# Expert rows added into one row per token in DRAM, with the routing weights folded into the gated products

## What was changed

DRAM now holds one row per token. Every scatter adds its rows to what lies there, and waits for the scatter before it to have landed. The weight of each slot is computed by the same one-hot matmul, which gets 128 columns instead of 66, and is multiplied into the second gating pass in place of the constant 0.5 (the factor is 0.5 times the weight). The matrices that this matmul reads now lie where the first buffer of normalised rows was, so the clearing of that buffer by GpSimd waits for the matmul. The index tables are made behind the gating of expert 0. At the end one row per token is read back and added plainly; the diagonal matrices and their matmuls are gone, and the one-hot matrices of the last two experts carry no weights. Four clears replace eight. The overflow branch is changed alike; its hunks are left out below.

```diff
--- before
+++ after
@@ -88,7 +88,7 @@
         arena = ctx.enter_context(nc.sbuf_tensor("arena", [P, ARENA], FP))
         PS = ctx.enter_context(nc.psum_tensor("PS", [P, 8, 512], FP))
 
-        y_d = nc.dram_tensor("y_rows", (2 * T * 2, 512), FP).ap()
+        y_d = nc.dram_tensor("y_rows", (T * 2, 512), FP).ap()
         hn2_d = nc.dram_tensor("hn2_rows", (T, D), FP).ap()
 
         top = [0]
@@ -252,8 +252,11 @@
         start = keep(64)
         big2 = arr(512)
         OR = view(MID + D, 512)
-        AB = view(MID + D + 512, 8 * (NE + 2))
-        OR_over, AB_over = view(MID + 1536, 512), view(MID + 768, 128)
+        AB = view(SC, 8 * 2 * NE)
+        OR_over, AB_over = view(MID + 1536, 512), view(MID + 768, 256)
+        w_tab = view(MEAN, NE)
+        w_over = view(MEAN + NE, 16)
+        w_now = view(MEAN + NE + 16, 1)
         ends = view(MID + D, 16 * NE, "p (b e) -> p b e", b=16)
         prod_over = view(PRM + 8, 256, "p (i e) -> p i e", i=NT)
         slots_of = view(PRM + 8, 256)
@@ -279,16 +282,14 @@
         hid = [view(MID + 256 * i, 256) for i in range(2)]
         hT = [view(MID + 512 + 256 * i, 256, "p (b g s) -> p b g s", b=2, g=2) for i in range(2)]
         ysb = [view(MID + D + 512 * i, 512) for i in range(2)]
-        C_SLOT, Y_SLOTS, F_SLOT, OVER_SLOTS = 182 % NSLOTS, (183 % NSLOTS, 184 % NSLOTS), 185 % NSLOTS, (190 % NSLOTS, 191 % NSLOTS, 189 % NSLOTS)
+        C_SLOT, Y_SLOT, F_SLOT, OVER_SLOTS = 182 % NSLOTS, 183 % NSLOTS, 185 % NSLOTS, (190 % NSLOTS, 191 % NSLOTS, 189 % NSLOTS)
         spread = [wslot[C_SLOT][:, 512 * e:512 * e + 512] for e in range(2)]
-        diag_w = wslot[C_SLOT][:, 1024:1536].rearrange("p (i t) -> p i t", i=NT)
         token_no = wslot[C_SLOT][:, 1536:2048]
         fgb = wslot[C_SLOT][:, 2048:3072]
-        yt = [wslot[Y_SLOTS[i // 4]][:, D * (i % 4):D * (i % 4) + D] for i in range(8)]
+        yt = [wslot[Y_SLOT][:, D * i:D * i + D] for i in range(NT)]
         fin = [wslot[F_SLOT][:, D * i:D * i + D] for i in range(NT)]
         y_over = wslot[188 % NSLOTS][:, 0:512]
         last_tok = view(PRM + 280, 2)
-        last_w = view(PRM + 282, 2)
 
 
 
@@ -455,7 +456,7 @@
 
                     y_clear = y_d.rearrange("(a p g) c -> a p (g c)", p=P, g=2)
                     sp.wait_ge(sem("const_ready"), 5)
-                    for a in range(8):
+                    for a in range(NT):
                         sp.dma_start(y_clear[a], view(QE, D)).then_inc(sem("y_cleared"), 16)
                 if n == C_PW + 1:
 
@@ -504,13 +505,12 @@
                 sp.wait_ge(sem("y_stored_over"), 16 * NX)
             with sp.Else():
                 sp.nop()
-            sp.wait_ge(sem("weights_used"), 185)
+            sp.wait_ge(sem("weights_used"), 184)
             sp.wait_ge(sem("y_stored0"), 16 * (NE // 2 - 1))
             sp.wait_ge(sem("y_stored1"), 16 * (NE // 2 - 1))
-            y_of = y_d.rearrange("(k i p g) c -> k i p (g c)", k=2, i=NT, g=2)
+            y_of = y_d.rearrange("(i p g) c -> i p (g c)", i=NT, g=2)
             for i in range(NT):
-                for k in range(2):
-                    sp.dma_start(yt[2 * i + k], y_of[k, i]).then_inc(sem(f"y_back{i}"), 16)
+                sp.dma_start(yt[i], y_of[i]).then_inc(sem(f"y_back{i}"), 16)
                 if i == 0:
                     sp.dma_start(fgb, final_g.partition_broadcast(P)).then_inc(sem("fg_loaded"), 16)
 
@@ -914,7 +914,7 @@
                 up(n)
                 if n == 0:
                     pe.wait_ge(sem("onehot_ready"), 1)
-                    slots_by_row(6, OR, AB, NE + 2).then_inc(sem("idx_done"), 1)
+                    slots_by_row(6, OR, AB, 2 * NE).then_inc(sem("idx_done"), 1)
                 if n == 1:
                     pe.wait_ge(sem("tables_ready"), 1)
                 if n == 2:
@@ -948,11 +949,8 @@
             for i in range(NT):
                 for e in range(2):
                     for g in range(2):
-                        pe.matmul(PS[:, 2 * i + g, :], spread[e][CAP * g:CAP * g + CAP, P * i:P * i + P], ysb[e][CAP * g:CAP * g + CAP, :],
-                                  start=(e == 0), stop=False)
-                pe.wait_ge(sem(f"y_back{i}"), 32)
-                for g in range(2):
-                    t = pe.matmul(PS[:, 2 * i + g, :], diag_w[:, i, :], yt[2 * i + 1][:, 512 * g:512 * g + 512], start=False, stop=True)
+                        t = pe.matmul(PS[:, 2 * i + g, :], spread[e][CAP * g:CAP * g + CAP, P * i:P * i + P], ysb[e][CAP * g:CAP * g + CAP, :],
+                                      start=(e == 0), stop=(e == 1))
                 t.then_inc(sem("combined"), 1)
 
 
@@ -1273,16 +1271,19 @@
 
                 e = n % 2
                 pool.wait_ge(sem(f"y_taken{e}"), n // 2 + 1)
+                if n:
+                    pool.wait_ge(sem(f"y_stored{1 - e}"), 16 * ((n - 1) // 2 + 1))
                 pool.nop().then_inc(sem("dma_index"), 1)
                 pool.indirect_dma_start(y_d, bass.IndirectOffsetOnAxis(ap=to_rows[:, n:n + 1], axis=0), ysb[e], None,
-                                        bounds_check=4 * T - 1, oob_is_err=False).then_inc(sem(f"y_stored{e}"), 16)
+                                        bounds_check=2 * T - 1, oob_is_err=False, compute_op=ALU.add).then_inc(sem(f"y_stored{e}"), 16)
             pool.wait_ge(sem("hn2_stored0"), 32)
             pool.wait_ge(sem("hn2_stored1"), 32)
+            pool.wait_ge(sem("idx_done"), 1)
             link(pool.memset(xg, 0.0))
             pool.wait_ge(sem("tables_ready"), 1)
             gather(1)
             pool.wait_ge(sem("to_rows_ready"), 1)
-            pool.wait_ge(sem("y_cleared"), 128)
+            pool.wait_ge(sem("y_cleared"), 64)
             for i in range(NPAIR):
                 if i + 2 < NPAIR:
                     pool.wait_ge(sem("rows_turned"), i + 1)
@@ -1647,8 +1650,8 @@
             link(dve.tensor_scalar(desc8, iota[:, 0:8], -1.0, 8.0, ALU.mult, ALU.add))
             link(dve.tensor_scalar(iota_low, iota[:, 0:CAP], -1000.0, None, ALU.add))
             link(dve.memset(ones64, 1.0))
-            link(dve.memset(half2[0:CAP], -2.0))
-            link(dve.memset(half2[CAP:P], -1.0))
+            link(dve.memset(half2[0:CAP], 0.0))
+            link(dve.memset(half2[CAP:P], 1.0))
             add_half(0, 0)
             add_half(0, 1)
             finish_h(0)
@@ -1690,6 +1693,7 @@
             A8 = A2.rearrange("p k (i e) -> p (k i) e", i=NT)
             ab3 = AB.rearrange("p (c n) -> p c n", c=2 * NT)
             dve.wait_ge(sem("logits_done"), NT)
+            dve.wait_ge(sem("hn2_stored0"), 32)
             tt(ab3[:, :, 0:NE], A8, each(slot, NE), ALU.mult)
             first_onehots(1)
             tt(big2.rearrange("p (k c) -> p k c", k=2), A2,
@@ -1703,7 +1707,7 @@
             tt(m4[4], m4[4], m4[5], ALU.mult)
             link(dve.reciprocal(wgt[0], m4[4]))
             tt(wgt[1], wgt[0], m4[3], ALU.mult)
-            tt(ab3[:, :, NE:NE + 2], A8[:, :, NE - 2:NE], each(view(PRM, 8), 2), ALU.mult)
+            tt(ab3[:, :, NE:2 * NE], A8, each(view(PRM, 8), NE), ALU.mult)
             dve.nop().then_inc(sem("onehot_ready"), 1)
             dve.wait_ge(sem("counts_done"), 1)
             link(dve.tensor_copy(Ccnt, PS[:, 6, 128:128 + NE]))
@@ -1725,33 +1729,38 @@
                 link(dve.tensor_scalar(tok, s0, float(T), -float(T), ALU.is_gt, ALU.mult))
                 link(dve.scalar_tensor_tensor(out=tok, in0=tok, scalar=-1.0, in1=s0, op0=ALU.add, op1=ALU.add))
                 tt(tok, tok, inv, ALU.add)
-                return s0, inv, tok
-
-            def destinations(s0, inv, dst):
-                link(dve.tensor_scalar(s0, s0, 2.0, half2, ALU.mult, ALU.add))
-                link(dve.tensor_tensor(dst, s0, inv, ALU.add))
-            def half_swiglu(i, e, s):
+                return tok
+
+            def destinations(tok, dst):
+                link(dve.tensor_scalar(dst, tok, 2.0, half2, ALU.mult, ALU.add))
+
+            def half_weights(dst, bank, n):
+                link(dve.tensor_scalar(dst, PS[:, bank, n:2 * n], 0.5, None, ALU.mult))
+            def half_swiglu(i, e, s, weight):
 
                 dve.wait_ge(sem("g_tanh" + s), i + 1)
                 ps = PS[:, 2 + e, :]
                 dve.scalar_tensor_tensor(out=hid[e], in0=hid[e], scalar=1.0, in1=ps[:, 0:256], op0=ALU.add,
                                          op1=ALU.mult).then_inc(sem("silu" + s), 1)
                 dve.wait_ge(sem("silu" + s), i + 1)
-                dve.scalar_tensor_tensor(out=hid[e], in0=hid[e], scalar=0.5, in1=ps[:, 256:512], op0=ALU.mult,
+                dve.scalar_tensor_tensor(out=hid[e], in0=hid[e], scalar=weight, in1=ps[:, 256:512], op0=ALU.mult,
                                          op1=ALU.mult).then_inc(sem("h_ready" + s), 1)
 
-            half_swiglu(0, 0, "0")
+            def weight_of(n):
+                return w_tab[:, n:n + 1]
+
             dve.wait_ge(sem("idx_done"), 1)
-            s0, inv, tok = indices(6, NE)
```

(43 more changed lines are left out.)

## The program it belongs to

```python
    top_p = top_p / jnp.sum(top_p, axis=-1, keepdims=True)
    weights = g_w * top_p
    expert_id = g_idx * EXPERTS_PER_GROUP + top_i
...
    def expert_block(args):
        xblk, e = args
        a = xblk @ w_gate[e]
        u = xblk @ w_up[e]
        return (jax.nn.silu(a) * u) @ w_down[e]

    yb = lax.map(expert_block, (xb, block_e)).reshape(P, D)
    y_slot = jnp.zeros((S, D), yb.dtype).at[order].set(yb[pos]).reshape(T, TOP_K, D)
    return jnp.einsum('tk,tkd->td', weights.astype(y_slot.dtype), y_slot)
```

## The kernel as it stood

| what | value |
|---|---|
| median of 3 runs | 1602.29 us (1600.33 to 1602.43) |
| profiled execution, its own time | 1600.63 us |
| its span | 1598.8 us |
| TensorE busy | 1403.5 us (88%) |
| VectorE busy | 491.7 us (31%) |
| ScalarE busy | 187.8 us (12%) |
| GpSimd busy | 239.5 us (15%) |
| DMA | 467.97 MB, mean 293 GB/s |
| chain that ended last | TensorE 50%, DMA 47%, VectorE 2% |
| one gating pass over 128x256, L1737 (64 of them) | 421 ns |
| copy of 128x64 out of PSUM, L1723 | 0.23 us |
| scatters to y_rows, L1277 | 62, from 646.4 to 1551.9 us |
| DMA on y_rows, issue to landing | 4.4 / 8.3 / 15.0 us (least, median, most) |

### One profiled run, no edit

The page is one execution under the profiler, slowest core; times in us unless marked ns, Lnnn a source line. Parts: engine busy times, 40 slices in busy tenths (PEclk is TensorE's granted clock), DMA queues, the critical chain, the costliest instruction groups (busy, mean ns, idle before and its releaser), DMA issues.

```text
span 1598.8 us, 18306 instructions
## 1 busy us (share of the span) xinstructions
PE 1403.5 (88%) x7838; PEld 810.2 (51%) x7838; DVE 491.7 (31%) x918; ACT 187.8 (12%) x368; POOL 239.5 (15%) x236
## 2 busy tenths in 40 slices
PE   8999999999999999999878778877877777777786
PEld 7888544555554456555444344444444444444442
DVE  2799977445322135311111110111111111111114
ACT  3004214222210011000000000000000000000001
POOL 1003803533220000111101101110110111111000
PEclk9999999999999999999999999999999999999999
DMA  7224221111118408999999999999999999999974
GB/s 221 73 86 159 74 84 53 53 53 53 53 53 293 188 31 361 408 424 424 424 426 423 425 424 426 426 424 426 424 424 425 425 424 426 425 426 425 425 307 183
DMA packets 72449, 467.97 MB, mean 293 GB/s; under 512 B 15004, under 2 KB 23512, under 8 KB 48303
## 3 DMA queue, kind: packets, MB, share of 16 engines
q1 hardware_dynamic: 62351, 456.38, 69.4%
q0 software_dynamic: 10000, 10.40, 1.9%
q10 hardware_dynamic: 16, 0.00, 0.0%
HBM read 466.33 MB, written 24.64 MB: 307 GB/s over the span
## 4 chain that ended last, share of the span: by engine, by line
PE 50%; DMA 47%; DVE 2%; issue 1%; ACT 0%; POOLq 0%; POOL 0%; SPq 0%; DVEq 0%; ACTq 0%
DMA arena<-w_ed 20%; PE PS L637 16%; DMA arena<-w_eg 15%; DMA arena<-w_eu 12%; PE PS L561 8%; PE PS L855 7%; PE PS L762 3%; PE PS L654 3%; PE PS L870 3%; PE PS L698 2%; PE PS L536 1%; PE PS L951 0%; PE PS L955 0%; PE PS L720 0%; PE PS L577 0%
## 5 line engine op out<-in xcount | busy, mean ns | idle before, releaser
L855 PE MATMUL PS<-arena 128*64 128x256 f32 x4096 | 496.5, 393 | 101.9 <-DMA arena<-w_eg 80.3
L855 PEld LDWEIGHTS PS<-arena 128*64 128x64 f32 x4096 | 302.9, 135 | 296.9 <-issue 130.9
L870 PE MATMUL PS<-arena 128*64 128x512 f32 x1024 | 233.3, 596 | 63.7 <-DMA arena<-w_ed 63.7
L637 PE MATMUL PS<-arena 128*128 128x512 f32 x576 | 251.4, 593 | 0.7 <-ACT arena L1002 0.7
L1800 DVE COPY arena<-PS 128x256 f32<-128x256 f32 x64 | 27.2, 425 | 536.9 <-PE PS L864 536.7
L870 PEld LDWEIGHTS PS<-arena 128*64 128x64 f32 x1024 | 79.6, 136 | 189.6 <-issue 186.7
L637 PEld LDWEIGHTS PS<-arena 128*128 128x128 f32 x576 | 108.0, 190 | 128.4 <-issue 127.1
L1417 DVE SCALAR_TENSOR_TENSOR arena<-arena 128x512 f32<-128x512 f32 x240 | 167.1, 773 | 0.0
L1277 POOL DMA_INDIRECT y_rows<-arena,to_rows x62 | 62.1, 1002 | 681.5 <-ACT arena L1141 672.7
L561 PE MATMUL PS<-arena 128*128 128x264 f32 x608 | 136.3, 386 | 0.0
L561 PEld LDWEIGHTS PS<-arena 128*128 128x128 f32 x608 | 115.4, 190 | 20.1 <-issue 0.4
(11 more groups left out here) (227 smaller groups left out, 834.1 us busy)
## 6 DMA issues: line engine op xcount, KB each, us to landing
arena<-w_eg SPq DMA_DIRECT2D x64, 2048.0 KB, 47.5
arena<-w_eu SPq DMA_DIRECT2D x64, 2048.0 KB, 46.8
arena<-w_ed SPq DMA_DIRECT2D x64, 2048.0 KB, 47.1
arena<-w_in SPq DMA_DIRECT2D x10, 2048.0 KB, 7.8
arena<-w_in SPq DMA_DIRECT2D x8, 1024.0 KB, 9.5
y_rows<-arena SPq DMA_DIRECT2D x8, 512.0 KB, 12.0
arena<-w_pw SPq DMA_DIRECT2D x2, 2048.0 KB, 7.8
arena<-w_out SPq DMA_DIRECT2D x2, 2048.0 KB, 16.4
```

Of the source, the lines that this page charges most:

```text
L637: t = pe.matmul(PS[:, b, :], w[:, k, P * c:P * c + P], moving[:, k, 0:T], start=(k == 0), stop=(k == KT - 1))
L855: t = pe.matmul(PS[CAP * g:CAP * g + CAP, bank, 256 * a:256 * a + 256], xv[:, k, col0:col0 + CAP], w[:, k, g], start=(k == 0), stop=(k == ...
L870: t = pe.matmul(PS[CAP * g:CAP * g + CAP, 6 + e, :], hT[e][:, j % 2, j // 2, :], w[:, j, 512 * g:512 * g + 512], start=(j == 0), stop=(j = ...
```

## On the chip

New time over old: 1.0066, so slower.

The change makes the kernel slower. Its median is 1612.27 us of 5 runs (1609.23 to 1613.98) against 1602.43 us of 5 runs before (1600.33 to 1603.03); the ratio is 1.0066, 95% interval 1.0055 to 1.0077, which is 8.8 to 12.3 us. The profiled execution has a span of 1610.5 us against 1598.8 us.

A forecast was written before the change was run, and what follows sets the result against it. The prediction took the weight stream, with full DMA engines, to bound the kernel. From 1602.3 us it added 6.5 for the accumulation and 2.5 for the start and took off 3.3 for the tail: 1608 us, range 1599 to 1619.

The forecast's parts named there:

- What bounds the kernel: From 800 to 1500 us the weight stream bounds, DMA share 1.01 at 425 GB/s; added DMA work there moves the end.
- The accumulation: In the 62 scatters, each reads its destination before writing it; between nothing and about 12 us, likeliest +6.5 us.
- The later tables at the start: At the experts' start, index tables and the rows of expert 2 come about 2.7 us later; priced +2.5 us.
- The tail: At the end, without the four diagonal matmuls per token tile, VectorE's own chain sets the end; -3.3 us.
- The wait of each scatter for the one before: In the experts, the serial wait fits: median landing of 8.3 us against some 15 us per expert.
- The other side: Accumulation costs the stream nothing, queued loads absorb the later tables, the tail's gain stays: 1599.0 us; faster by over 0.2%: 0.14.

## Looking back

### Why the prediction was right in direction and low by 4 us

The main cause of the outcome is the accumulation in the scatters. With that flag alone added to the kernel before, the time went from 1600.5 to 1612.2 us; with that flag alone taken out of the changed kernel, it was 1600.7 us beside 1600.5. An added row of 2 KB takes 176 ns of a DMA engine, and the same engines bring the weights that TensorE waits for. The forecast was 1608 us with a range of 1599 to 1619, and 1612.27 us was measured.

- **What bounds the kernel.** The prediction said that between 800 and 1500 us the DMA engines are full and that added DMA work there moves the end. Right: with the change they are equally full and move 420 instead of 425 GB/s, and the outputs of the experts grow later by about 0.23 us each as soon as TensorE waits for weights.
- **The accumulation, predicted at +6.5 us. This is the term that was mis-sized.** The scattered rows were put at 12 us of all engines, and the addition at a bit over half as much again, at most the same again. Measured: +12.2 us (9.4 to 14.7) with the addition alone. A row of 2 KB that took 85 ns as a packet of its own takes 176 ns when it is added, so the time per row doubles in full; the scatters also send 2994 more packets of 8 B (28.8 us in sum). The trace counts 13.9 us more work for each of 16 engines. That is above even the upper bound of the forecast, as much again or 12 us; the value called likeliest, a bit over half, had no row behind it. The total missed by less than it might have, and that was luck: in all three profiles with adding scatters the program's end is 3.0 us shorter, which was not forecast and is very likely part of the +12.2. Without it the stream's price would be some 15 us and the total 7 us above the forecast, an estimate from these two numbers.
- **The later tables at the start, predicted at +2.5 us.** A wider one-hot matmul and the gating of expert 0 ahead of the index tables were to make the rows of expert 2 about 2.7 us late, where the queued loads run thin. The gate of expert 2 was 2.7 us late in the change. With the start alone changed it was 2.2 us late, the DMA share fell to 0.65 from 651 to 656 us (0.96 before), and the kernel took +2.3 us (1.0 to 3.7): right.
- **The tail, predicted at -3.3 us.** With one read-back and no diagonal matmuls in the kernel before, which leaves out the rows of the second choice, -4.2 us (-5.6 to -2.6), and 3.7 us in the profile: right, and by the chain that was named. Without the four diagonal matmuls of each tile TensorE is done early, and VectorE's sums and norms set the end.
- **The wait of each scatter for the one before, predicted to be free.** Alone it gave a ratio of 1.0006 (0.9996 to 1.0015): right. With addition and wait the kernel took 1613.87 us beside 1612.24 with the addition alone, with overlapping intervals, so no cost is shown there either.
- **The other side.** The forecast's way to a faster kernel, 1599 us, asked that the addition cost the stream nothing and that the later tables be absorbed; both failed. Plain writes in the changed kernel brought it only back to the time of before, a ratio of 1.0002 (0.9992 to 1.0012): in the profile the start cost 3.4 us there and the tail won 3.7.

What stays open: the 13.9 us are a mean over 16 engines, while the last expert's output came 16.6 us later in the profile with the addition alone. That execution took 1614.24 us, 2.0 us over the kernel's median, which may be most of the difference. Single engines cannot be told apart in these views, so whether one of them carries more of the added rows is not shown.

### What to carry to other kernels

In a kernel that a weight stream bounds, price a scatter by its packets: here an added row of 2 KB took 176 ns and a written one 85 ns on the same engines that bring the weights, so saving a read-back and a few matmuls at the end could not pay for it. A gain in the tail is had once, a cost in the stream as often as there are experts; the shorter tail alone was worth 4.2 us, in a kernel that left out the rows of the second choice. And where an index table gates the first gathers, 2 us of lateness can pass through to the end if the queued loads run out just there: here the outputs of the experts stayed about 2 us late to the last one.

### What was not expected of the hardware

- The traffic counts do not show the addition. The queue's megabytes go from 10.40 to 10.43, and HBM read stays at 466.33 MB in the kernel before and in the one with the addition alone, though 2022 rows of 2 KB were added to what lay in DRAM. Only the packets' number and time tell: 10000 to 13968, and 1.9% to 2.7% of the engines' span.
- The scatter instruction itself takes longer on GpSimd, 1573 ns in the median for an adding one and 999 ns for a plain one in the otherwise same kernel. Between 700 and 1500 us the waits of the changed kernel have no row in which an engine waits for GpSimd, so nothing shows that this made it slower.
- All three profiles with adding scatters end 3.0 us sooner behind the last store. In SyncE's waits, the one for TensorE's sequencer at the end of the program is 1.1 us long there and 4.1 us in the five others. The rows of the kernel before and of the kernel after:

```profile
SPq L69 <- PEq L69: 4.1, 1, 4.1
...
SPq L69 <- PEq L69: 1.1, 1, 1.1
```

  Nothing in the kernel's own work explains it, and the cause is open. It is why the spans differ by 11.7 us where the last norm differs by 14.7 us.
- The gate of expert 2 took 5.44 us in the kernel before, where the mean granted clock from 646 to 651 us was 0.66, so in part at the lower level of 1.2 GHz, after TensorE had been busy 1.75 of the 5 us ahead of it. In the profile after, it had been busy 3.29 of those 5 us, the clock stayed at 1.00 (2.4 GHz), and the gate took 3.84 us. Of the 2.7 us that this gate was late only 1.1 us were left at the next expert. In the profile of the changed kernel with plain writes TensorE had been busy 3.12 of the 5 us, and the clock was 0.59 there nonetheless; 3.45 us were left. What decides it is not shown. So a single profile can be off by 2 us at this place, and the price of the start is taken from the timed runs.
